# One-hot operands of a gate matmul laid out token by token, and all down low parts on GpSimd

### What is the reference?

```python
idx = e1 * PEER_N_KEYS + e2
gate = jax.nn.softmax(sc.astype(jnp.float32), axis=-1)
pre = jnp.einsum("td,thkd->thk", xt, down[idx])
act = (jax.nn.gelu(pre.astype(jnp.float32), approximate=False) * gate).astype(xt.dtype)
return jnp.einsum("thk,thkd->td", act, up[idx])
```

### Which lines change?

The one-hots had the token as the innermost index, four tokens of two bytes each, so that one token's 128 expert columns were read 8 bytes apart. Now the expert is the innermost index and each token's 128 columns lie side by side. The two one-hots are made by two instructions, which compare with the float32 `iota` of the constants instead of a bf16 copy, and the key and the gate are now the operands repeated along the innermost index. The low parts of all 128 down units of a layer are made by GpSimd; the waits and counts follow. `rows` repeats a row vector over a new outer index, `over` and `over4` repeat each element over a new innermost index.

```diff
-NODD = (NK - GU) // 2
-NPOOL = GU + NODD
+NPOOL = NK
 NVEC = NU - NPOOL
...
-        OHE = sb("OHE", P, GB, 2, NK, TB, dt=BF16)
-        OHG = sb("OHG", P, GB, 3, NK, TB, dt=BF16)
+        OHE = sb("OHE", P, GB, TB, NK, dt=BF16)
+        OHK = sb("OHK", P, GB, TB, NK, dt=BF16)
+        OHG = sb("OHG", P, GB, 3, TB, NK, dt=BF16)
...
                     for t in range(TB):
                         for q in range(3):
-                            ins = mm(bank[6 + b][:, t * NK:(t + 1) * NK], OHE[:, b, 0, :, t],
-                                     OHG[:, b, q, :, t], q == 0, q == 2)
+                            ins = mm(bank[6 + b][:, t * NK:(t + 1) * NK], OHE[:, b, t, :],
+                                     OHG[:, b, q, t, :], q == 0, q == 2)
...
-                    keys = ET[:, :, tok].rearrange("p k (a t) -> p k a t", a=1).broadcast_to([P, 2, NK, TB])
-                    iota = IOTA[:].rearrange("p (a e) t -> p a e t", a=1).broadcast_to([P, 2, NK, TB])
-                    tt(OHE[:, b], keys, iota, ALU.is_equal).then_inc(S["oe_ready"], 1)
-                    dve.wait_ge(S["oe_ready"], l * NB + s + 1)
-                    both = OHE[:, b, 1].rearrange("p (q e) t -> p q e t", q=1).broadcast_to([P, 3, NK, TB])
-                    tt(OHG[:, b], both, rows4(GP[:, :, tok], NK), ALU.mult).then_inc(S["oh_ready"], 1)
+                    first, second = ET[:, 0, tok], ET[:, 1, tok]
+                    tt(OHK[:, b], over(second, NK), rows(cp("iota"), TB), ALU.is_equal).then_inc(S["oe_ready"], 1)
+                    tt(OHE[:, b], over(first, NK), rows(cp("iota"), TB), ALU.is_equal).then_inc(S["oe_ready"], 1)
+                    dve.wait_ge(S["oe_ready"], 2 * (l * NB + s) + 1)
+                    both = OHK[:, b].rearrange("p (q t) e -> p q t e", q=1).broadcast_to([P, 3, TB, NK])
+                    tt(OHG[:, b], both, over4(GP[:, :, tok], NK), ALU.mult).then_inc(S["oh_ready"], 1)
...
-                low(GU, 0, 0, 0)
                 one_hot(0)
                 one_hot(1)
                 for s in range(NB):
...
                         one_hot(s + 1)
-                    if n % 2:
-                        low(n + 1, (n + 1) % 2, (n + 1) % 4, 0)
                     gated(s)
...
-                with pool.Fori(0, GU // SLOTS) as i:
+                with pool.Fori(0, NK // SLOTS) as i:
                     for b in range(SLOTS):
                         low(b, b % 2, b, i * SLOTS)
-                with pool.Fori(0, NODD // 2) as i:
-                    for b in (1, 3):
-                        low(GU + b, 1, b, i * SLOTS)
```

More of the change, by code:

```diff
@@ L382, in up @@
                 def up(v, slot, turn):
-                    sp.wait_ge(S["vlo_done"], turn + (l * NVEC + NODD + v - SLOTS + 1))
+                    sp.wait_ge(S["vlo_done"], turn + (l * NVEC + v - SLOTS + 1))
                     sp.dma_start(raw[:, slot], d["up"][l][bass.ds(turn + v, 1)].rearrange("a p m -> p (a m)"))\
@@ L391, in _ @@
                     down(slot, slot, 0)
-                with sp.Fori(0, GU // SLOTS) as i:
+                with sp.Fori(0, NK // SLOTS - 1) as i:
                     for b in range(SLOTS):
@@ L395, in _ @@
                         down(SLOTS + b, b, i * SLOTS)
[L396 to L402, removed]
                 for b in range(SLOTS):
[L404 to L407, removed]
+                    sp.wait_ge(S["plo_done"], (l + 1) * NPOOL - SLOTS + b + 1)
                     sp.dma_start(raw[:, b], d["up"][l][b]).then_inc(raw_in[b], 16)
@@ L800, in gates, with down @@
                         for q in range(3):
-                            ins = mm(bank[6 + b][:, t * NK:(t + 1) * NK], OHE[:, b, 0, :, t],
-                                     OHG[:, b, q, :, t], q == 0, q == 2)
+                            ins = mm(bank[6 + b][:, t * NK:(t + 1) * NK], OHE[:, b, t, :],
+                                     OHG[:, b, q, t, :], q == 0, q == 2)
                     ins.then_inc(S["g_mm"], 1)
                 def low_part(u, turn):
-                    if u < GU:
+                    if u < NK:
                         pe.wait_ge(S["plo_done"], turn + (l * NPOOL + u + 1))
[L809 to L812, removed]
-                    else:
-                        pe.wait_ge(S["vlo_done"], turn + (l * NVEC + (u - GU) // 2 + 1))
-                def down(n, b, turn, between=None, pair=None):
+                    else:
+                        pe.wait_ge(S["vlo_done"], turn + (l * NVEC + u - NK + 1))
+                def down(n, b, turn, between=None):
                     pe.wait_ge(S["gelu_done"], turn + (l * NK + n + 1))
@@ L824, in down @@
                         between()
-                    low_part(n, turn if pair is None else pair)
+                    low_part(n, turn)
                     for k in range(KD):
@@ L868, in _ @@
                     for b in range(2):
-                        down(GU + b, b, i * 2, lambda: gates(l * NB + b, b, i * 2), i)
+                        down(GU + b, b, i * 2, lambda: gates(l * NB + b, b, i * 2))
                 for n in range(GU + NB, NK):
```

### What did one profiled run look like?

How to read it: one execution, slowest core, us unless ns; L and a number is a source line. 1 busy time by engine, 2 the same in 40 slices (tenths; PEclk the granted TensorE clock), 3 DMA queues, 4 the chain that set the end, 5 groups by cost and what they waited for, 6 DMA issues and landing times.

```text
span 3102.9 us, 54395 instructions
## 1 busy us (share of the span) xinstructions
PE 2879.6 (93%) x20890; PEld 2655.3 (86%) x20890; DVE 1784.0 (57%) x2785; ACT 1068.5 (34%) x1744; POOL 527.9 (17%) x220
## 2 busy tenths in 40 slices
PE   7899778899999999999998996798999999999998
PEld 5788557789999999999976885577899999999997
DVE  1754654229856666666627537532497566666665
ACT  1212211025544335555403112100355433455553
POOL 0000020018842220000000001100288322200000
PEclk9999888999999999999999998789999999999999
DMA  5222212334543335555451222113354433455553
GB/s 198 94 71 69 89 40 82 122 104 162 162 143 122 121 119 173 182 177 182 154 198 66 82 69 85 58 68 136 110 162 163 130 121 121 129 178 180 180 179 122
DMA packets 114363, 395.92 MB, mean 128 GB/s; under 512 B 18195, under 2 KB 19731, under 8 KB 112853
## 3 DMA queue, kind: packets, MB, share of 16 engines
q1 hardware_dynamic: 105444, 381.28, 37.4%
q10 hardware_dynamic: 8816, 13.27, 1.4%
HBM read 385.44 MB, written 8.53 MB: 127 GB/s over the span
## 4 chain that ended last, share of the span: by engine, by line
PE 62%; issue 22%; POOL 8%; DVE 6%; ACT 1%; DMA 0%; POOLq 0%; ACTq 0%; SPq 0%; DVEq 0%
PE bank L418 62%; POOL WHL L1732 8%; DVE arena L1220 4%; ACT arena L899 1%; POOL arena L1728 1%; DVE arena L1318 0%; DVE arena L1434 0%; DVE hT L1228 0%; ACT L899 0%; DVE arena L1224 0%; DVE arena L1228 0%; DVE NRM L1238 0%; DVE arena L1283 0%; DVE arena L1450 0%; DMA COM<-com 0%
## 5 line engine op out<-in xcount | busy, mean ns | idle before, releaser
L418 PE MATMUL bank<-HHL,WHL 128*128 128x264 f32 x6144 | 795.5, 288 | 27.6 <-POOL WHL L1732 21.9
L418 PEld LDWEIGHTS bank<-HHL,WHL 128*128 128x128 f32 x6144 | 763.6, 190 | 37.9 <-POOL WHL L1732 29.0
L418 PE MATMUL bank<-AHL,WHL 128*128 128x264 f32 x6144 | 748.7, 284 | 0.0
L418 PEld LDWEIGHTS bank<-AHL,WHL 128*128 128x128 f32 x6144 | 748.5, 188 | 0.0
L899 ACT ACTIVATE WHL<-raw 128x1024 fp32r<-128x1024 f32 x512 | 542.3, 1060 | 336.1 <-PE bank L418 334.4
L1732 POOL TENSOR_TENSOR WHL<-raw,WHL 128x1024 fp32r<-128x1024 f32 x188 | 485.3, 2589 | 1013.2 <-ACT WHL L899 1013.2
L418 PE MATMUL bank<-hT,ring 128*128 128x264 f32 (+1 forms) x2496 | 595.9, 397 | 14.2 <-DVE hT L1228 11.7
L418 PEld LDWEIGHTS bank<-hT,ring 128*128 128x128 f32 x2496 | 476.8, 193 | 107.6 <-DVE hT L1228 12.5
L1220 DVE TENSOR_TENSOR WHL<-raw,WHL 128x1024 fp32r<-128x1024 f32 x324 | 395.0, 1219 | 26.2 <-ACT WHL L899 26.2
L418 PEld LDWEIGHTS bank<-arena 64*64 64x64 f32 (+3 forms) x3200 | 268.6, 162 | 136.6 <-DVE arena L1220 97.8
L418 PE MATMUL bank<-arena 64*64 64x64 f32 (+7 forms) x3200 | 294.1, 252 | 96.4 <-DVE arena L1220 89.1
(11 more groups left out here) (108 smaller groups left out, 1397.4 us busy)
## 6 DMA issues: line engine op xcount, KB each, us to landing
raw<-down SPq DMA_DIRECT2D x256, 512.0 KB, 3.5
raw<-up SPq DMA_DIRECT2D x256, 512.0 KB, 3.5
ring<-wm SPq DMA_DIRECT2D x100, 1024.0 KB, 5.0
arena<-hs ACTq DMA_DIRECT2D x2, 1280.0 KB, 6.1
o_hs<-arena ACTq DMA_DIRECT2D x2, 1280.0 KB, 4.5
arena<-cm SPq DMA_DIRECT2D x2, 1160.0 KB
arena<-rs SPq DMA_DIRECT2D x4, 512.0 KB, 8.3
o_rs<-arena ACTq DMA_DIRECT2D x4, 512.0 KB, 5.1
```

Of the source, the lines that this page charges most:

```text
L418: return pe.matmul(out, lhsT, rhs, start=start, stop=stop)
```

### How fast was the old version?

| what | value |
|---|---|
| median of 3 runs | 3104.83 us (3104.26 to 3105.77) |
| profiled execution: time, span | 3104.68 us, 3102.9 us |
| busy, whole span: PE, weight loads, VectorE, ScalarE, GpSimd | 93%, 86%, 57%, 34%, 17% |
| from 900 to 1000 us (gate units): busy PE, weight loads, VectorE, ScalarE, GpSimd | 100.00, 98.57, 63.29, 40.17, 27.29 us |
| same stretch, granted TensorE clock | 1.00 of full |
| gate units | 66 in each of 2 layers |

### What was expected?

The prediction put a gate unit between TensorE's 3.73 us and VectorE's 4.0, likeliest about 3.85 instead of 4.33; saving 0.48 us on 132 units, 63 us, gave 3042 us, range 3015 to 3082.

### Faster or slower?

The edit cost 3.8% of the run time.

| | time | ratio to before |
|---|---|---|
| before (4 runs) | 3105.3 us (3104.26 to 3105.87) | |
| after (4 runs) | 3224.85 us (3221.7 to 3227.7) | 1.0378, 95% interval 1.0365 to 1.039 |

The change made the kernel 3.8% slower, by 119.5 us. First the windows view of the changed kernel for one stretch of gate units, answering the busy times in the table of before; its columns are the stretch, then busy us (and instructions) of each engine, the granted clock, the DMA share and GB/s.

What follows compares the result with a forecast made beforehand.

Steps and rivals of the forecast that it cites:

- The gate matmuls are held back by the 8-byte step: TensorE's 12 gate matmuls per unit: read side by side, about 61 ns each, 0.73 us together instead of 1.30.
- TensorE's unit: Down and gate matmuls of one gate unit on TensorE: 3.73 us predicted, by itself 3026 us for the kernel.
- VectorE's instructions without the fast bf16 pace: VectorE in gate units: 0.17 us plus 1.03 ns per element, so 0.69 us per one-hot, 1.75 for OHG instead of 0.96.
- The sum of about 4.0 us per unit: VectorE's one-hots, OHG and two gate products per gate unit; VectorE alone would give about 3061 us.
- GpSimd needs 2.59 us for each low part: GpSimd making every down low part: 2.59 us each, said to fit into a unit, with two buffers leaving room for latency.
- The way to the other side: Slower case: gate matmuls keep 108 ns, VectorE's longer instructions stretch some 15% to 4.6 us, 3140 us; slower given chance 0.08.

### Why was the prediction wrong?

The prediction was 3042 us with a range from 3015 to 3082; measured were 3224.85 us. The main cause is that GpSimd's low part and VectorE's instructions with two SBUF inputs run one after the other, and that the change made both longer in a unit: VectorE's two one-hots and OHG (a one-hot times the gate) take 2.87 us instead of 1.60, from start to start (its own low part, 1.22 us in every second unit, had left), and GpSimd makes a low part in every unit instead of every second. A gate unit went from 4.33 to 5.25 us, paced by VectorE and GpSimd in turn, and 132 x 0.92 us is 121 us, against 119.5 measured. The number that shows it: with GpSimd's low part in these units cut to 8 of 1024 columns (the rest left out), and nothing else changed, a unit took 3.66 us and the kernel 3017.66 us, over 200 us less than the changed kernel (on a chip where the kernel before took 3112.83).

- *The gate matmuls are held back by the 8-byte step and will take 0.73 us instead of 1.30.* Right. They took 0.69 us, 57 ns each instead of 108. TensorE's unit was put at 3.73 us and a time of 3026 us by TensorE alone; with GpSimd's part all but removed the unit took 3.66 us and the kernel 3017.66.
- *VectorE's instructions without the fast bf16 pace: 0.69 us for a one-hot, 1.75 us for OHG.* Right: 0.68 and 1.75 us. The sum of about 4.0 us per unit was too high, since one instruction starts before the last one's record ends. The distances from start to start are 0.60, 0.61, 1.66 and 0.44 us (one-hot, one-hot, OHG, and the bank product, stored activations times the new gates in PSUM), and about 0.25 for the GT product (one unit's activations times its gates, both inputs in SBUF): 3.56 us, just below TensorE's 3.66. The last two grow within a layer, and with GpSimd's part all but removed VectorE was busy for 99.89 us in 100, so the two engines are then nearly level. The Trainium skill (VectorE: DVE Perf Modes, What auto-detection actually checks) asks for 16-bit tensors with step +1 or -1 for the fast pace. The trace agrees: OHG, with its repeated gate operand, went from 958 to 1745 ns for 1536 elements, and a one-hot against a float32 row takes as long for 512 elements (678 ns) as the bf16 pair took for 1024 (686 ns).
- *GpSimd needs 2.59 us for each low part, which fits into a unit.* This is the step that failed. It laid GpSimd's time beside VectorE's, as if the two could overlap. They cannot: in each unit about 2.2 us of the low part stand after OHG and hold up the next VectorE instruction with two SBUF inputs, the GT product, of which only 0.44 us is hidden under the bank product, which reads PSUM. With 1024, 512 and 8 columns the low part ended 2.23, 1.14 and 0.07 us after OHG. The sum should have been 0.60 + 0.61 + 1.66 for the one-hots and OHG, and 2.38 from the start of the bank product until the low part and the GT product behind it are through: 5.25 us. The Trainium skill (SBUF — State Buffer, SBUF: two separate sides) has the rule: a VectorE instruction with two SBUF inputs and a GpSimd one that reads SBUF lock each other out, and whichever starts first holds for its whole length. The traces agree, with the GT product of 120 elements ending 0.13 us after GpSimd's low part, and GpSimd's 8 columns ending 0.07 us after OHG.
- *The way to the other side: VectorE stretched by some 15% beside a busier GpSimd, 3140 us.* The direction and the engines were right, the mechanism and the size were not. VectorE's instructions are not stretched in proportion: OHG kept its 1745 ns, while the GT product, the next with two SBUF inputs, waited as a whole, 0.31 us becoming 2.01.

The trace of the kernel before already held the sign. Its OHG products took 958 ns in the median but 3047 at most (min/median/max in the first line below). In one of the two long ones, OHG began 0.57 us after a low part of GpSimd's had begun, and ended 0.82 us after that part's end (881.57 + 3.05 = 884.62 against 881.00 + 2.80 = 883.80):

```profile
L1220 DVE TENSOR_TENSOR OHG<-OHE,GP x132: 957/958/3047, 880.0 to 2694.3; 128x1536 bf16<-128x1536 bf16 x132
881.00 2.80 POOL L1732 TENSOR_TENSOR WHL<-raw,WHL 128x1024 fp32r<-128x1024 f32 x1 [3.44 <-ACT WHL L899]
881.57 3.05 DVE L1220 TENSOR_TENSOR OHG<-OHE,GP 128x1536 bf16<-128x1536 bf16 x1
```

Neither part of the change explains the loss without the other engine's work. With the low parts moved to GpSimd and the old layout kept, the kernel took 3110.84 us, the same as before (ratio 1.0005), because the low part fell into 1.97 us in which VectorE was idle, and under the bank product. With the new layout and the low parts divided as before it took 3195.73 us (ratio 1.0282), for VectorE no longer has such a gap: the units with a low part on each engine took 6.40 us, the others, with none, 3.52. With every low part of these units on VectorE it took 3147.03 us, 78 us less than with GpSimd's help, although VectorE then made a low part more per unit (1.13 us). Only with the low parts of these units all but left out was the new layout a gain (ratio 0.9694); with none of the three divisions of whole low parts that were tried was the kernel faster than before.

### What carries over to other kernels?

Before moving an elementwise instruction to GpSimd, if both read SBUF, add its time to VectorE's instructions with two SBUF inputs, not beside them; in these runs it overlapped with VectorE's idle time and with a product that had one operand in PSUM (VectorE instructions with a single input were not tried). An instruction whose length does not follow its size, such as 120 elements in 2.01 us, is likely waiting; a maximum far above the median in a view is the place to start: look for what ended just before it did. And a layout that suits TensorE has to be paid for by the engine that writes it: here 0.61 us per unit gained on TensorE cost about 1.3 us on VectorE, in one-hots and OHG (2.87 us from start to start against 1.60).

### What did the runs show of the hardware that was not expected?

- GpSimd's low part and VectorE's instructions with two SBUF inputs exclude each other in both directions, and the record of the one that waits runs from its issue: a GpSimd instruction on 8 columns has 1.56 us, one of VectorE on 120 elements 2.01 us, where 148 took 0.31 without the wait. The trace puts such time down as busy, so VectorE's 100% is partly waiting: the GT products add up to 261.2 us, where the same ones of before had a median of 296 ns, 136 x 0.296 = 40 us.
- With both operands of a bf16 matmul of 128 columns read at a step of 8 bytes, one takes 108 ns, and side by side 57 ns, both at the granted clock of 1.00. Which of the two operands matters was not tried.
